# Output projection weights: sixteen 256 KB pieces or four 1 MB units

**Profile.** How to read it: one execution, slowest core, us unless ns; L and a number is a source line. 1 busy time by engine, 2 the same in 40 slices (tenths; PEclk the granted TensorE clock), 3 DMA queues, 4 the chain that set the end, 5 groups by cost and what they waited for, 6 DMA issues and landing times. The chain is left out here.

```text
span 1166.2 us, 15968 instructions
## 1 busy us (share of the span) xinstructions
PE 1028.9 (88%) x5483; PEld 863.6 (74%) x5483; DVE 737.7 (63%) x1184; ACT 718.2 (62%) x1269; POOL 213.7 (18%) x544
## 2 busy tenths in 40 slices
PE   6999997658999999995999945799999998956996
PEld 5889886556888888784888733588888877745885
DVE  5355555346676776873655576469898888772454
ACT  6566656356777777764533244358778777763665
POOL 3633342141211112000000054012121212010000
PEclk9999999778999999997999969799999999987999
DMA  8301000010000000004986156479999999985222
GB/s 278 110 28 33 28 11 14 19 46 1 1 1 19 2 18 0 1 19 139 350 288 219 73 199 252 162 236 375 368 376 373 364 384 364 385 251 209 80 74 90
DMA packets 77658, 181.88 MB, mean 156 GB/s; under 512 B 6854, under 2 KB 17129, under 8 KB 77586
## 3 DMA queue, kind: packets, MB, share of 16 engines
q1 hardware_dynamic: 70320, 159.86, 37.5%
q0 software_dynamic: 4608, 16.78, 5.6%
q10 hardware_dynamic: 2658, 4.31, 1.0%
HBM read 151.56 MB, written 31.47 MB: 157 GB/s over the span
## 5 line engine op out<-in xcount | busy, mean ns | idle before, releaser
L2376 DVE TENSOR_TENSOR ex_w_lo<-ex_raw,ex_w_hi 128x2048 fp32r<-128x2048 f32 x91 | 205.1, 2288 | 41.0 <-ACT ex_w_hi L2302 41.0
L2302 ACT ACTIVATE ex_w_hi<-ex_raw 128x2048 fp32r<-128x2048 f32 x91 | 171.1, 1912 | 36.7 <-DMA ex_raw<-in_w_e_up_dram 15.0
L1294 ACT ACTIVATE la_pt_hi<-la_turned 128x512 fp32r<-128x512 f32 x128 | 70.8, 596 | 48.7 <-PE la_turned L1176 47.7
L1430 DVE TENSOR_TENSOR la_pt_lo<-la_turned,la_pt_hi 128x512 fp32r<-128x512 f32 x128 | 82.4, 685 | 27.3 <-ACT la_pt_hi L1294 26.8
L1422 DVE TENSOR_REDUCE la_mx<-la_score 128x1 f32<-128x1024 f32 x64 | 77.7, 1214 | 3.9 <-PE la_score L1167 3.9
L1286 ACT ACTIVATE la_probs<-la_score,la_nm 128x1024 f32<-128x1024 f32 x64 | 71.6, 1119 | 8.1 <-DVE la_nm L1424 8.0
L1176 PE MATMUL la_turned<-ident,la_probs 128*128 128x128 f32 x512 | 69.7, 275 | 5.3 <-DVE la_qk_lo L1417 2.9
L1176 PEld LDWEIGHTS la_turned<-ident,la_probs 128*128 128x128 f32 x512 | 58.5, 142 | 17.4 <-DVE la_qk_lo L1417 6.4
L2212 POOL DMA_INDIRECT x_acc<-ex_o,tokens x16 | 39.3, 2454 | 164.4 <-ACT ex_o L2322 164.4
L563 PE MATMUL mx_prod<-mx_w_hi,mx_xT_hi 128*128 128x512 f32 (+2 forms) x192 | 69.3, 361 | 0.0
L564 PE MATMUL mx_prod<-mx_w_lo,mx_xT_hi 128*128 128x512 f32 (+2 forms) x192 | 66.1, 344 | 0.0
(11 more groups left out here) (326 smaller groups left out, 2876.3 us busy)
## 6 DMA issues: line engine op xcount, KB each, us to landing
ex_raw<-in_w_e_gate_dram SPq DMA_DIRECT2D x32, 1024.0 KB, 17.2
ex_raw<-in_w_e_up_dram SPq DMA_DIRECT2D x32, 1024.0 KB, 16.4
ex_raw<-in_w_e_down_dram SPq DMA_DIRECT2D x32, 1024.0 KB, 15.4
mx_rows<-in_x_dram SPq DMA_DIRECT2D x8, 512.0 KB, 3.8
op_rows<-y SPq DMA_DIRECT2D x8, 512.0 KB, 5.6
ex_raw<-in_w_out_dram SPq DMA_DIRECT2D x16, 256.0 KB, 6.9
op_res<-in_x_dram SPq DMA_DIRECT2D x8, 512.0 KB, 10.0
x_acc<-op_xo SPq DMA_DIRECT2D x8, 512.0 KB, 6.8
```

The lines of the kernel that those rows point to most:

```text
L1294: act.activation(pt_hi[:, g % 2, 4 * b:4 * b + 4, j * P:(j + 1) * P], bank(u, b, last)[:, :].rearrange("p (k q) -> p k q", k=4), ACT.Copy) ...
L1430: dve.tensor_tensor(here(pt_lo), bank(u, b, last)[:, :].rearrange("p (k q) -> p k q", k=4), view32(here(pt_hi)), ALU.subtract).then_inc(lo ...
L2302: act.activation(w_hi[:, u, :], slots.raw(u, e), ACT.Copy).then_inc(hi_ready[u], 1)
L2376: dve.tensor_tensor(w_lo[:, u, :], slots.raw(u, e), view32(w_hi[:, u, :]), ALU.subtract).then_inc(lo_ready[u], 1)
```

**Timings so far.**

| what | before |
| --- | --- |
| time, median of 3 runs | 1169.66 us (1169.03 to 1169.68) |
| the profiled execution's own time | 1167.99 us |
| span of its profile | 1166.2 us |
| TensorE busy in the span | 1028.9 us (88%) |
| 541 to 562 us (projection's start): TensorE busy, granted clock | 14.47 of 21.00 us, 0.70 |
| 562 to 600 us: TensorE busy, granted clock | 37.11 of 38.00 us, 1.00 |
| 600 to 640 us: TensorE busy, granted clock | 40.00 of 40.00 us, 1.00 |
| 0 to 12 us: TensorE busy | 1.81 of 12.00 us |

**Task.**

```python
y = jnp.concatenate([rms_norm(ya, g_out_a[i]), rms_norm(yb, g_out_b[i])], axis=-1)
x = x + y @ w_out[i]                       # 1024 x 1024 by 1024 x 1024, float32
h = rms_norm(x, norm_ffn_g[i])
x = x + ec_moe(h, w_router[i], ...)        # routing needs every row of h
```

**Change tried.**

`w_out` is loaded in four units of two chunks. Within each group of 512 rows (A, then B), partition p takes rows 4p to 4p+3, so that a unit puts two neighbouring rows of 4 KB each, one run of 8 KB, into each partition. Chunk c of a group is then the rows 4p+c. To match, the transposes of `y` read every fourth column of the group, and the output gains are loaded in the same order, each row of the gains gathering every fourth element. The order in which ScalarE and VectorE split the sixteen pieces is kept; each piece waits for its unit.

```diff
@@ mix_stage, block.scalar @@
             for at, gain in gains:
                 n = gain.shape[0] // P
-                act.dma_start(gain_rows[at:at + n, :], gain.rearrange("(k p) -> k p", p=P)).then_inc(gain_in, 16)
+                runs = GAINS["out"] <= at < GAINS["out"] + KC
+                with nc.allow_non_contiguous_dma(reason="512 gains, of each fourth row"):
+                    act.dma_start(gain_rows[at:at + n, :], gain.rearrange("(p k) -> k p" if runs else "(k p) -> k p", p=P)).then_inc(gain_in, 16)
@@ output_projection @@
-        raw = [slots.ring[:, n // 4, (n % 4) * 512:(n % 4 + 1) * 512] for n in range(2 * KC)]
+        raw = [slots.ring[:, n % KC // 2, (n % 2) * D + n // KC * 512:(n % 2) * D + (n // KC + 1) * 512] for n in range(2 * KC)]
@@ block.sync @@
-            def w_piece(n):
-                b, k = divmod(n, KC)
-                sp.dma_start(raw[n], w_out[k * P:(k + 1) * P, half(b)]).then_inc(piece_in[n], 16)
+            def w_unit(m):
+
+                g, c = divmod(m, 2)
+                part = w_out[g * W:(g + 1) * W, :].rearrange("(p c q) d -> c p q d", c=2, q=2)
+                sp.dma_start(slots.view(slots.ring, m, 2), part[c]).then_inc(piece_in[m], 16)
 
             load_rows(0)
-            for n in range(KC):
-                w_piece(n)
+            w_unit(0)
+            w_unit(1)
             load_rows(1)
-            for n in range(KC, 2 * KC):
-                w_piece(n)
+            w_unit(2)
+            w_unit(3)
@@ block.tensor, y_columns @@
+                of_group = rows[:, t % 3, :].rearrange("t (g q c) -> t g c q", g=2, c=4)
                 for c in range(4):
-                    k = 4 * h + c
-                    last = pe.transpose(out[:, c * P:(c + 1) * P], rows[:, t % 3, k * P:(k + 1) * P], ident[:, :])
+                    last = pe.transpose(out[:, c * P:(c + 1) * P], of_group[:, h, c, :], ident[:, :])
@@ block.scalar, split_hi @@
-                    act.wait_ge(piece_in[n], 16)
+                    act.wait_ge(piece_in[k // 2], 16)
```

More of the change, by code:

```diff
@@ L1572, in output_projection @@
             nc, ctx, *["op_" + n for n in ("fgain_in", "wr_in", "wr_scaled", "wr_hi_ready", "wr_lo_ready")])
-        piece_in = sems(nc, ctx, *[f"op_piece_in{i}" for i in range(2 * KC)])
+        piece_in = sems(nc, ctx, *[f"op_piece_in{i}" for i in range(KC // 2)])
         rows_in = sems(nc, ctx, *[f"op_rows_in{i}" for i in range(3)])
```

**Forecast.** It took the projection's start to be bound by weights arriving, with TensorE then busy without gaps. Units 5, gains 1.5 and stride about 1 us, less near 1 us taken up later, gave 1176.0 us, range 1170.5 to 1185.0.

**Effect.** The kernel now needs 1.4% more time.

The changed kernel took 1185.62 us (median of 4 runs, 1183.39 to 1186.6) against 1169.35 us (1168.61 to 1169.68) for the kernel before: a ratio of 1.0143, 95% interval 1.0128 to 1.0158, so 16.3 us slower. The median is 0.6 us above the upper end of the forecast's range, 1185.0 us; two of the four runs lie inside it (1184.75 and 1183.39).

The account below looks back on a forecast made before the run.

Parts of the forecast that it names:

- the gains' price: Kernel's start: 1,024 gathered elements of 4 bytes ahead of TensorE's first transpose cost 1 to 2 us, 1.5 in the sum.
- the coarser units: Projection's start: units bring both column halves together, so the second tile's product starts 4 to 6.5 us later.
- fewer issues: Projection's start: fewer issues and longer runs win back two slow slices of the DMA queues, about 0.8 us.
- the stride: Transposes of eight tiles: reads 16 bytes apart, one chance in four of losing up to 8 us; about 1 in the sum.
- the longer runs: Projection's weight loads: with fewer issues win back about 0.8 us; strongest opposite case, queues well over 400 GB/s, about 1167.5 us.

**Why the prediction was wrong.**

The forecast was 1176.0 us (1170.5 to 1185.0) and the measured time 1185.62: the direction was right, the loss 2.5 times what was forecast.

**The main cause.** The change loads the 1,024 output gains by every fourth element, at the very start, on the scalar engine's queue, while the sync engine's queue loads the first stage's weights. With these two loads alone put into the kernel before, the time rose from 1168.95 to 1179.85 us: 10.9 of the 16.3 us. TensorE's first instruction, the transpose of the gains, waits for them, and they land late only beside the weights. When the weights were issued only after the gains had landed, the whole changed kernel took 1174.39 us, the same elements had landed by 10.26 us instead of 21.52, and the first product started at 14.65 us, as in the kernel before. So the elements are not slow by themselves; they are slow beside the stream of weights. That they lose the time by taking turns with the weights' packets on the same DMA engines is the likely mechanism, argued from packet counts and not shown.

**The step that failed: the gains' price.** The forecast put the gathered gains at 1 to 2 us, an estimate with no row behind it, since none of the kernel's loads gathers single elements. They cost 11.3 us from trace to trace (first product at 25.91 us against 14.61) and 10.9 us of time by themselves. The estimate counted what the elements add ahead of the transpose and left out the weights' stream beside them. Where each of the eight gained rows was loaded by a DMA of its own, 616 packets of their queue, nearly all of them gains, and 700 of the weights passed between 12 and 16 us: about one for one. The Trainium skill, DMA: Bandwidth & Descriptors (Queues, rings and completion order), says that a DMA engine goes round-robin between the queues that have work for it, packet by packet, with some 9 to 17 descriptors in a packet. These counts fit the round-robin, if a packet of the profile, here one element, stands for a packet in the skill's sense; no run shows that it does. In the changed kernel itself it was 246 to 1,238 in the same 4 us, one for five, but from 7 to 8 us 307 to 110, so the pace isn't fixed. The Trainium skill, DMA: Bandwidth & Descriptors (Why a DMA increments its semaphore by 16 and not by 1), has a DMA's engines follow from the size of its slowest dimension that is not 1, which gives four for a load of four rows and sixteen for one row of 128 elements. That would fit the counts between 12 and 16 us; the trace doesn't name the engine of a packet, so that part is argued, not shown.

**What it did not turn on.** Not the number of elements alone: with only one vector gathered (512 elements) the transpose of the gains still started at 19.52 us. Nor ScalarE, which could begin its own work only once its issues were through (18.89 us instead of 8.75): loaded row by row, the issues were done 5 us sooner and the transpose still stood until 19.17 us for the landing. Nor, at least there, the end of the stream of weights: with the rows loaded one by one the weights' queue still kept the DMA engines full from 18 to 19 us (306 packets, 106.0% of the sixteen engines' time), and the gains were there at 19.17 us. Why 512 elements land almost as late as 1,024 stays open; in all kernels with gathered gains beside the weights they were there only between 19.2 and 21.5 us. The packet records of the traces add one thing: the 16 contiguous rows of 512 bytes that are issued behind the gathered gains, and that the transpose waits for too, passed only between 16.9 and 20.7 us in the changed kernel; before, all gain rows had passed by 9.4 us.

**The step that held: the coarser units.** The forecast had each unit bring both halves of the columns, so that the pieces of the left half come late, and read the arrivals off the DMA rates: 549.4, 551.8, 555.9 and 558.6 us. ScalarE's splits began at 562.84, 565.32, 569.07 and 572.37, which less the 13.71 us by which the stage started later is 549.13, 551.61, 555.36 and 558.66. Added up again, the rates of before reach those bytes at 549.0, 551.7, 555.7 and 558.3 us; with 1 us until a load is seen that is 0.6 to 0.9 us later than the forecast has it, about the 0.8 us that it let fewer issues win back. The queues did win: they moved 420 GB/s against 392 over 8 us of the stage, and 415 with units whose runs are 4 KB. Still the last units came when they were expected. The second tile's product came at 569.93 on that scale, inside the 569 to 571 foretold. The units and the stride without the gathered gains cost 4.85 us (1173.80 against 1168.95), where the sum had 5 for the units and about 1 for the stride, less about 1 to be taken up later: in that kernel the stage was 6.3 us longer at its last logits, of which 4.85 were left in the time. Whether it is the size of the units or that each brings both halves, no run separates.

**Runs and stride.** The forecast gave the longer runs 0.8 us at most and the stride one chance in four of up to 8 us. Units of 1 MB with runs of 4 KB and plain transposes took 1174.00 us, within 0.2 us of those with runs of 8 KB and a stride of four. So together they moved the time by nothing that can be seen, and a cost of 8 us for the stride is out. The stride isn't quite free: the weight load of a transpose went from 141 to 213 ns and eight transposes from 1.04 to 1.12 us, about 0.6 us over the stage, which is lost in the spread of the runs.

**The rest.** From the first product to the last output tile of latent attention the changed kernel's profile is 2.4 us longer than that of before (525.5 against 523.1 us). The change touches nothing there, and the two other kernels with contiguous gains show 526.1 and 526.7 us for the same stretch, so this isn't put down to the change. From the projection's first issue to its last logits it is 6.6 us longer (133.4 against 126.8), and behind them 1.7 us shorter (495.0 against 496.7). With the 11.3 us of the start that is the whole 18.6 us between the two profiles, which are of a slower and a faster execution than the medians.

**What to carry to other kernels.**

Price a gathered load by its elements and by what else the DMA engines carry at that moment: 4 KB in single floats held up this kernel for 11 us beside a stream of weights, and cost nothing that could be seen once the weights were issued behind it. Look for whatever a relayout needs elsewhere (here two small vectors at the kernel's start), and at what waits for it first. And where a stage starts by waiting for weights, load what the first product reads first: here larger transfers that bring the later half along put the second tile's products 5.6 us later although the rate rose from 392 to 420 GB/s.

**What the runs showed of the hardware.**

- An element of 4 bytes occupied its DMA engine for about 12 ns (4.5% of sixteen engines while 246 gain packets passed in 4 us), and yet the 1,024 of them, issued at 4.1 and 4.4 us beside the weights, and the two loads behind them were there only at 21.5 us.
- A gathered load held the issuing queue after the fact: its own issue took 0.28 to 0.32 us when it is the first, the next load's issue then stood for 3.20 to 4.42 us, and the one behind two gathered loads for 5.23 to 7.68. With no weights beside them these were 1.95 and 1.25 us.
- Small elements can slow the large packets too: with each gathered row loaded by itself, the weights' queue moved 0.97 MB between 12 and 16 us instead of 1.43.
- Loads of weights into 128 partitions moved 392 GB/s with runs of 2 KB in pieces of 256 KB, 415 with runs of 4 KB and 420 with runs of 8 KB in units of 1 MB (means over 8 us, the rows of `y` and `x` among them).
- TensorE's weight load of 128x128 floats read with a stride of 16 bytes took 213 ns against 141 ns without one.
